# Forget gates as float32 matmuls in the four column quarters of the array, in place of a rounded split

## The chip, the cores and the metric

The kernel runs on all 8 cores of one Trainium2 chip. Each core computes 64 of the 512 tokens and exchanges nothing with the others. The time is that of the device, in microseconds, of the slowest core.

## The reference, cut to what matters

One layer of a decoder: a mixer of three kinds of attention heads, a cross-attention into 256 memory tokens, and a gated MLP, each followed by a layer norm. The change touches only the forget gates of the four "fox" heads:

```python
h = x @ w_in[l]                       # x: 512 x 1024; ff is 4 of its columns
fq, fk, fv, ff, dq, dk, dv, cq, ck, cv = jnp.split(h, split_points, axis=-1)
...
log_f = jax.nn.log_sigmoid(f_logit.astype(jnp.float32) + b_f.astype(jnp.float32))
c = jnp.cumsum(log_f, axis=1).transpose(0, 2, 1)
...
s = jnp.where(causal, s + cb[..., :, None] - c[..., None, :], NEG_INF)
```

So the gates are a product of x (512 x 1024) with a 1024 x 4 matrix, then a log-sigmoid and a running sum over the 512 tokens.

## The kernel before, in words

Each core holds x transposed, as 8 tiles of 128 features by 512 tokens (`x_raw`). Most products are made of rounded operands: ScalarE rounds a float32 tile to its high part (`x_hi` at L1269 in `round_tokens`, weights `w_hi` at L1240 in `round_strip`), and VectorE or GpSimd subtracts it from the original to get the low part (`x_lo` at L1606 in `low_tokens`; the weights' low halves `w_lo` at L1588 by VectorE or at L641, `split_low`, by GpSimd). A product is then three matmuls of type float32r: high with high, high with low, low with high.

The weights come as a stream of units, loaded by SyncE in their order. TensorE works through them in the order written out in its block: the four value units (`first_value_unit`, L701, into PSUM banks 0 to 3), the forget gates (`forget_logits`, L676, into bank 4), two key units (`whole_unit(4)` and `whole_unit(5)`, L721), then at L757 to L759 a wait for `gate_vec` 4 and the transpose of the last 66 forget sums, then the key units 6 and 7, and everything else.

The forget gates are 16 matmuls: for each of the 8 tiles k, the gates' weights `gate_w[:, k, :]` stand in the array, and `x_hi` and then `x_lo` stream through. `gate_w` has 36 columns: the high parts of the four gates in columns 0 to 3, zeros, and the low parts in columns 32 to 35, so that the result's rows 0 to 3 and 32 to 35 are to be added. VectorE zeroes `gate_w` at L1577, and `split_gates` fills it at L1616 and L1618, between its splits of x tiles 3 and 4.

When the last gate matmul is done (`ff_done`), this chain follows, each step waiting for the one before:

- VectorE, after its share of `keep_values(0)` (L1651): L1655 copies rows 32 to 35 from PSUM to SBUF, L1656 adds rows 0 to 3 and the bias, L1659 takes the absolute value (both of its operands are the same tile in SBUF).
- ScalarE: exp at L1289 and log at L1291.
- VectorE: L1662 combines two tiles in SBUF, L1665 is the scan over the tokens, which makes `gate_vec` 4.
- TensorE: the transpose at L758; ScalarE sends the sums to DRAM and reads them back, broadcast (L1295, L1297).

GpSimd's order is written out at L663 to L668: the low halves of units 2, 3 and 4 (L641), then `make_bias(0)` (L649, L651), which first waits for the tables' DMA (`tables_loaded`), the low half of unit 5, `make_bias(1)`, the low half of unit 6, a few constants (L656 to L661), the low half of unit 7. Unit 5 can't start on TensorE before its low half is made (`parts_wait`).

Of the kernel before, what the change touches and what calls it, by code (L numbers as in the profile page):

```python
# [22 lines left out]
F32 = mybir.dt.float32  # L23
F32R = mybir.dt.float32r
ALU = mybir.AluOpType
# [4 lines left out]
P = 128  # L30
# [4 lines left out]
FOX, DIFF, DIL = 4, 4, 8  # L35
# [12 lines left out]
KT = D // P  # L48
# [22 lines left out]
COL_BF = COL_DIFF_G + 1  # L71
COL_VALID = COL_BF + 1
COL_LAM = COL_VALID + 1
GATE_LO = 32
COL_ONES = COL_LAM + 4 * (HD // 2)
N_COLS = COL_ONES + NQ

# [215 lines left out]
def build_layer(nc, stream, x_window, x_query, mem_rows, mem_cols, params, gate_cols, tables, last_norm, gate_sums, out):  # L293
    ctx = ExitStack()

    def sb(name, shape, dt=F32, stack=ctx):
        return stack.enter_context(nc.sbuf_tensor(name, shape, dt))

    def sem(name):
        return ctx.enter_context(nc.semaphore(name))  # L300

    with ctx:
# [17 lines left out]
        forget_k = forget_rows[0:NQ, :].rearrange("p (h k) -> p h k", h=FOX)  # L320
        forget_q = sb("forget_q", [NQ, FOX])

        gate_w = sb("gate_w", [P, KT, GATE_LO + FOX], F32R)
        gate_raw = sb("gate_raw", [P, KT * FOX])
        prob_rows = sb("prob_rows", [P, 4 * SEQ])
        prob = prob_rows[0:NQ, :].rearrange("p (s k) -> p s k", s=4)
# [24 lines left out]
        x_raw = sb("x_raw", [P, KT, SEQ], F32, kv)  # L351
        x_hi = sb("x_hi", [P, KT, SEQ], F32R, kv)
        x_lo = sb("x_lo", [P, KT, SEQ], F32R, kv)
# [34 lines left out]
        fg = prob[0:FOX, :, :]  # L388

        ps = ctx.enter_context(nc.psum_tensor("ps", [P, 8, 512], F32))  # L390
# [33 lines left out]
        gates_loaded = sem("gates_loaded")  # L424
# [19 lines left out]
        q_hi_done = sem("q_hi_done")  # L444
        q_evac = sem("q_evac")
        ff_done = sem("ff_done")
        gate_w_split = sem("gate_w_split")
        gate_vec = sem("gate_vec")
        gate_act = sem("gate_act")
        forget_q_turned = sem("forget_q_turned")  # L450
# [217 lines left out]
                    make_constants()  # L668
        @block.tensor
        def _(pe):  # L670
            def forget_logits(t, k):


                if t == 0 and k == 0:
                    pe.wait_ge(gate_w_split, 3)
                mm = pe.matmul(ps[0:GATE_LO + FOX, 4, :], gate_w[:, k, :], (x_hi, x_lo)[t][:, k, :],  # L676
                               start=(k == 0 and t == 0), stop=(k == KT - 1 and t == 1))
                if k == KT - 1 and t == 1:
                    mm.then_inc(ff_done, 1)

            def warm_up(times, bank=7):
                for _ in range(times):
# [2 lines left out]
            def first_value_unit(n):  # L685

                hi, lo = part(True, n), part(False, n)
                for h in range(2):
                    k = 2 * n + h
                    cs = slice(h * 512, (h + 1) * 512)  # L690
                    for t, (w, x) in enumerate([(hi, x_hi), (lo, x_hi), (hi, x_lo)]):
                        if t == 0:
                            pe.wait_ge(x_hi_done, k + 1)
                        elif t == 2:
                            pe.wait_ge(x_lo_done, k + 1)
                        elif n < 2 and h == 0:
                            pe.wait_ge(first_half_lo[n], 1)
                        else:
                            parts_wait(pe, n)
                        for tok in range(TT):  # L700
                            mm = pe.matmul(ps[:, tok, :], x[:, k, tok * P:(tok + 1) * P], w[:, cs],  # L701
                                           start=(k == 0 and t == 0), stop=(k == KT - 1 and t == 2))
                mm.then_inc(split_used, 1)
# [43 lines left out]

            for n in range(4):
                first_value_unit(n)
            for k in range(KT):  # L750
                forget_logits(0, k)
                forget_logits(1, k)

            whole_unit(4)
            whole_unit(5)
# [2 lines left out]
            mm = pe.transpose(ps[0:NQ, 4, 0:FOX], fg[:, 2, Q0:SEQ], ident[0:FOX, 0:FOX])  # L758
# [217 lines left out]
            for k in range(KT):  # L976
                mm = pe.transpose(ps[0:NX, X1_BANKS[k // 4], (k % 4) * P:(k % 4 + 1) * P], x1[:, k, :], ident[:, :])
# [116 lines left out]
            def memory_output(n, piece):  # L1094

                i = split_index("mo", n)
                bank, first, width = MO_PIECES[piece]
                for t, (x, hi) in enumerate([(in_hi, True), (in_hi, False), (in_lo, True)]):
                    if t == 2 and n % 4 == 0 and piece == 0:
                        pe.wait_ge(mv_lo_done, n // 4 + 1)  # L1100
                    mm = pe.matmul(ps[0:NQ, bank, 0:width], x[:, n, 0:NQ], part(hi, i)[:, first:first + width],  # L1101
                                   start=False, stop=(n == KT - 1 and t == 2))
                return mm
# [12 lines left out]
            for n in range(KT - 2):  # L1116
# [3 lines left out]
                for piece in range(3):  # L1120
                    mm = memory_output(n, piece)
# [4 lines left out]
            for piece in range(3):  # L1126
                for n in (KT - 2, KT - 1):
                    parts_wait(pe, split_index("mo", n))
                    mm = memory_output(n, piece)
# [79 lines left out]
            for bank in MEAN_BANKS:  # L1209
                for h in range(2):  # L1210
                    pe.matmul(ps[OWN * h:OWN * (h + 1), bank, 0:2], ident[:, OWN * h:OWN * (h + 1)], eps_pair[:, :],
                              start=True, stop=False, skip_group_check=True)
# [7 lines left out]
            for bank in MEAN_BANKS:  # L1220
                for h in range(2):
                    mm = pe.matmul(ps[OWN * h:OWN * (h + 1), bank, 0:2], pair_mean[:, :], half_moments, start=False,
                                   stop=True, skip_group_check=True)
# [341 lines left out]
        def _(vec):  # L1565
            steps = [0]

            def chain(ins):

                steps[0] += 1  # L1570
                ins.then_inc(vec_step, 1)
                vec.wait_ge(vec_step, steps[0])
# [1 line left out]
            vec.memset(act_flat[:, KT * NQ:], 0.0).then_inc(spares_zeroed, 1)  # L1574
            vec.wait_ge(ident_made, 1)
            vec.tensor_copy(lift[:, :], ident[0:NQ, 0:NX])
            vec.memset(gate_w[:, :, :].bitcast(F32), 0.0).then_inc(gate_w_split, 1)  # L1577
            vec.memset(eps[:, :], LN_EPS).then_inc(ones_made, 1)
            vec.memset(head_ones[:, :], 0.0).then_inc(ones_made, 1)
            vec.wait_ge(ones_made, 2)  # L1580
# [23 lines left out]
            def low_tokens(k):  # L1604
                vec.wait_ge(x_hi_done, k + 1)
                vec.tensor_tensor(x_lo[:, k, :], x_raw[:, k, :], x_hi[:, k, :].bitcast(F32), ALU.subtract)\  # L1606
                    .then_inc(x_lo_done, 1)

            def split_gates():

                given = gate_raw[:, :].rearrange("p (k h) -> p k h", k=KT)
                vec.wait_ge(gates_loaded, 16)
                vec.wait_ge(gate_w_split, 1)
                vec.tensor_copy(gate_w[:, :, 0:FOX], given).then_inc(gate_w_split, 1)  # L1616
                vec.wait_ge(gate_w_split, 2)
                vec.tensor_tensor(gate_w[:, :, GATE_LO:], given, gate_w[:, :, 0:FOX].bitcast(F32), ALU.subtract)\  # L1618
                   .then_inc(gate_w_split, 1)

            for n in range(2):
                low_first_half(n)
                low_tokens(2 * n)
                low_second_half(n)
                low_tokens(2 * n + 1)
            split_gates()
            for k in range(KT // 2, KT):
                low_tokens(k)

# [22 lines left out]

            keep_values(0)
            vec.wait_ge(ff_done, 1)
            chain(vec.tensor_copy(fg[:, 1, :], ps[GATE_LO:GATE_LO + FOX, 4, :]))  # L1655
            vec.scalar_tensor_tensor(fg[:, 0, :], ps[0:FOX, 4, :], cols[0:FOX, COL_BF:COL_BF + 1], fg[:, 1, :], ALU.add,  # L1656
                                     ALU.add).then_inc(gate_vec, 1)
            vec.wait_ge(gate_vec, 1)
# [393 lines left out]
def build_program(nc):  # L2052
    def given(name, shape):
        return nc.dram_tensor(name, shape, F32, kind="ExternalInput").ap()

    stream = given("stream", [N_UNITS, P, STRIP])
    x_window = given("x_window", [KT, P, SEQ])
    x_query = given("x_query", [NQ, D])
    mem_rows = given("mem_rows", [P, MT, D])
    mem_cols = given("mem_cols", [P, KT, MEM])  # L2060
    params = given("params", [P, N_COLS])
    gate_cols = given("gate_cols", [P, KT * FOX])
    tables = given("tables", [NQ, 3, SEQ])
    last_norm = given("last_norm", [P, 2, D // 2])
    gate_sums = nc.dram_tensor("gate_sums", [FOX, SEQ], F32, kind="Internal").ap()
    out = nc.dram_tensor("out", [OWN, D], F32, kind="ExternalOutput").ap()
    build_layer(nc, stream, x_window, x_query, mem_rows, mem_cols, params, gate_cols, tables, last_norm, gate_sums, out)
# [105 lines left out]
```

## Time and profile before

| | |
|---|---|
| median of 3 runs | 312.32 us (311.87 to 312.81) |
| the profiled execution's own time | 313.62 us |
| its span on the slowest core, core 5 | 311.8 us |
| spans of the 8 cores | 308.3 to 311.8 us |
| TensorE busy, core 5 | 297.1 us, 95% |
| VectorE busy | 219.6 us, 70% |
| ScalarE busy | 176.6 us, 57% |
| GpSimd busy | 21.1 us, 7% |
| granted TensorE clock, all cores | 0.995 to 0.997 of full |

PE is TensorE, DVE is VectorE, ACT is ScalarE, POOL is GpSimd; PEld stands for TensorE's weight loads, which overlap its matmuls. All times are counted from the start of a core's span. L12 is line 12 of the kernel. A float32r matmul shows as one record, a float32 matmul as two. Matmuls are pipelined, so that the next starts before one has ended.

### The profile page before, as it was taken

To read this page: it belongs to the slowest core of one execution; us is meant where nothing else is said; L and a number is where in the kernel's file an instruction comes from. 1 tells how busy PE (TensorE), PEld (TensorE's weight loads), DVE (VectorE), ACT (ScalarE), POOL (GpSimd) and SP (SyncE) were. 2 spreads that over 40 slices of the span, in tenths; PEclk is the share of its full clock that TensorE was granted. 3 is DMA by queue.
4 is the path that set the end of the run, shared out by engine and by line. 5 is a ranking of instruction groups with operands and counts; after the bars stand their busy time and mean duration, and the time that the engine had idled before them with its cause. 6 is when DMAs were issued, how large, how long until landed. Compare 5 with 4: busy or idle time off the path is not lost.

```text
span 311.8 us, 4849 instructions; the slowest of 8 cores (308.3 to 311.8 us)
## 1 busy us (share of the span) xinstructions
PE 297.1 (95%) x1741; PEld 209.4 (67%) x1741; DVE 219.6 (70%) x438; ACT 176.6 (57%) x328; POOL 21.1 (7%) x21
## 2 busy tenths in 40 slices
PE   0999999999999999999999999999999999999992
PEld 0788688666767877655489999988565546454530
DVE  2763581987979748797834537798799999696423
ACT  3721422885556445557235457664799979494340
POOL 0143493000000000000000000000000000000000
PEclk9999999999999999999999999999999999999998
DMA  6738999999200032367999992999999999999901
GB/s 153 253 135 247 304 351 310 274 330 323 74 0 0 2 135 70 135 207 236 322 300 343 349 344 69 314 296 315 363 336 339 329 307 348 326 353 338 336 9 35
DMA packets 21463, 74.92 MB, mean 240 GB/s; under 512 B 2549, under 2 KB 2933, under 8 KB 21117
## 3 DMA queue, kind: packets, MB, share of 16 engines
q1 hardware_dynamic: 20618, 71.29, 69.2%
q10 hardware_dynamic: 821, 3.32, 3.4%
q8 instruction: 14, 0.23, 0.3%
q14 instruction: 10, 0.08, 0.1%
HBM read 74.32 MB, written 0.27 MB: 239 GB/s over the span
## 4 chain that ended last, share of the span: by engine, by line
PE 88%; ACT 5%; DMA 2%; issue 2%; DVE 1%; SPq 0%; ACTq 0%
PE ps L1160 15%; PE ps L721 14%; PE ps L701 8%; PE ps L735 7%; PE ps L1189 6%; PE ps L775 6%; PE ps L1001 5%; PE ps L1061 4%; PE ps L1101 4%; PE ps L813 3%; PE ps L1045 2%; PE ps L1012 2%; PE ps L911 2%; DMA x_raw<-x_window 2%; PE ps L921 2%
## 5 line engine op out<-in xcount | busy, mean ns | idle before, releaser
L1240 ACT ACTIVATE w_hi<-ring 128x1024 fp32r<-128x1024 f32 x49 | 51.3, 1057 | 24.1 <-DMA ring<-stream 14.6
L1588 DVE TENSOR_TENSOR w_lo<-ring,w_hi 128x1024 fp32r<-128x1024 f32 x43 | 51.8, 1217 | 2.8 <-ACT w_hi L1240 1.7
L721 PE MATMUL ps<-x_hi,w_hi 128*128 128x512 f32 x64 | 25.6, 399 | 0.0
L721 PE MATMUL ps<-x_hi,w_lo 128*128 128x512 f32 x64 | 25.0, 390 | 0.0
L721 PE MATMUL ps<-x_lo,w_hi 128*128 128x512 f32 x64 | 25.0, 390 | 0.0
L1517 ACT ACTIVATE bias_rows<-ps,cols 128x64 f32<-128x64 f32 x44 | 15.0, 402 | 10.2 <-PE ps L1169 10.2
L1321 ACT ACTIVATE prob_rows<-prob_rows,neg_max 66x512 f32<-66x512 f32 x20 | 14.4, 719 | 7.7 <-DVE neg_max L1721 7.7
L1160 PE MATMUL ps<-w_hi,in_hi 128*66 128x512 f32 x44 | 17.5, 398 | 0.4 <-ACT in_hi L1412 0.4
L1588 DVE TENSOR_TENSOR w_lo_last<-ring,w_hi_last 128x1024 fp32r<-128x1024 f32 x12 | 14.5, 1217 | 4.1 <-ACT w_hi_last L1240 4.1
L1160 PE MATMUL ps<-w_hi,in_lo 128*66 128x512 f32 x44 | 17.3, 393 | 0.0
L1160 PE MATMUL ps<-w_lo,in_hi 128*66 128x512 f32 x44 | 17.3, 393 | 0.0
L701 PE MATMUL ps<-w_hi,x_hi 128*128 128x512 f32 x32 | 9.5, 424 | 8.1 <-ACT x_hi L1269 8.1
L1995 DVE SCALAR_TENSOR_TENSOR bias_rows<-ps,cols,bias_rows 128x64 f32<-128x64 f32 x44 | 10.3, 274 | 8.7 <-ACT bias_rows L1517 8.7
L641 POOL TENSOR_TENSOR w_lo<-ring,w_hi 128x1024 fp32r<-128x1024 f32 x6 | 14.4, 2395 | 22.1 <-ACT w_hi L1240 22.1
L1645 DVE TENSOR_TENSOR k_lo<-ps,k_hi 128x512 fp32r<-128x512 f32 x8 | 5.5, 686 | 14.6 <-ACT k_hi L1246 14.6
L1721 DVE CUSTOM_DVE_ANT_0 prob_rows<-ps,bias_rows 66x512 f32<-66x512 f32 x20 | 13.0, 684 | 3.4 <-PE ps L813 1.4
L1240 ACT ACTIVATE w_hi_last<-ring 128x1024 fp32r<-128x1024 f32 x12 | 12.7, 1055 | 4.5 <-DMA ring<-stream 4.1
L1588 DVE TENSOR_TENSOR w_lo_more<-ring,w_hi_more 128x1024 fp32r<-128x1024 f32 x11 | 13.4, 1219 | 2.4 <-ACT w_hi_more L1240 2.4
L721 PEld LDWEIGHTS ps<-x_hi,w_hi 128*128 128x128 f32 x64 | 12.0, 188 | 2.9 <-issue 0.4
L721 PEld LDWEIGHTS ps<-x_lo,w_hi 128*128 128x128 f32 x64 | 12.0, 188 | 2.6
L1328 ACT ACTIVATE prob_t<-ps 128x264 f32<-128x264 f32 x16 | 5.6, 389 | 14.4 <-PE ps L832 14.4
L721 PEld LDWEIGHTS ps<-x_hi,w_lo 128*128 128x128 f32 x64 | 12.0, 188 | 2.3
(287 smaller groups left out, 728.6 us busy)
## 6 DMA issues: line engine op xcount, KB each, us to landing
ring<-stream SPq DMA_DIRECT2D x98, 512.0 KB, 13.9
extra<-stream SPq DMA_DIRECT2D x18, 512.0 KB, 13.8
prob_rows<-stream SPq DMA_DIRECT2D x6, 512.0 KB, 14.1
forget_rows<-stream SPq DMA_DIRECT2D x6, 512.0 KB, 14.0
x_raw<-x_window SPq DMA_DIRECT2D x8, 256.0 KB, 7.1
ring<-stream SPq DMA_DIRECT2D x4, 256.0 KB, 6.9
mem_t<-mem_cols ACTq DMA_DIRECT2D x1, 1024.0 KB, 9.0
mem_tok<-mem_rows ACTq DMA_DIRECT2D x1, 1024.0 KB, 13.1
```

The source lines that it names most:

```text
L641: pool.tensor_tensor(part(False, n), slot(u), part(True, n).bitcast(F32), ALU.subtract).then_inc(part_lo_pool, 1)
L701: mm = pe.matmul(ps[:, tok, :], x[:, k, tok * P:(tok + 1) * P], w[:, cs], start=(k == 0 and t == 0), stop=(k == KT - 1 and t == 2))
L721: mm = pe.matmul(ps[:, bank, :], w[:, rows], x[:, k, :], start=(k == 0 and t == 0), stop=(k == KT - 1 and t == 2))
L735: mm = pe.matmul(ps[:, tok, :], x[:, 2 * q + k, ts], w[:, cs], start=(q == 0 and k == 0 and t == 0), stop=(q == 3 and k == 1 and t == 2))
L775: mm = pe.matmul(ps[0:width, banks[h], :], x[:, n, 0:width], w[:, cs], start=(n == 0 and t == 0 and fresh), stop=(n == KT - 1 and t == 2))
L1001: mm = pe.matmul(ps[:, MEMQ_BANKS[j % 2], h * NQ:h * NQ + WIDE], slot(u)[:, c:c + P], act_flat[:, f * NQ:f * NQ + WIDE], start=(k == 0), s ...
L1160: mm = pe.matmul(ps[0:NQ, UP_BANKS[i % 2], :], x[:, k, 0:NQ], w[:, cs], start=(k == 0 and t == 0), stop=(k == KT - 1 and t == 2))
L1189: mm = pe.matmul(ps[OWN * h:OWN * (h + 1), DOWN_BANK, :], gated[:, i, :], slot(u)[:, 512 * h:512 * (h + 1)], start=False, stop=(i == FT - ...
L1240: act.activation(part(True, n), slot(u), ACT.Copy).then_inc(part_hi, 1)
L1321: act.activation(row, row, ACT.Exp, bias=neg_max[:, m:m + 1], scale=-1.0, accum_out=den[:, m:m + 1]).then_inc(exp_done, 1)
L1517: ins = act.activation(conv[:, i % 2, j, :], ps[:, UP_T_BANKS[g][i % 2], j % 2 * NQ + HALO:(j % 2 + 1) * NQ], ACT.Identity, bias=col(COL_C ...
L1588: vec.tensor_tensor(part(False, n), slot(u), part(True, n).bitcast(F32), ALU.subtract)\
```

## The change

`gate_w` and its split are gone. The gates' float32 weights as loaded (`gate_raw`, 4 columns for each tile k) and x as loaded (`x_raw`) are multiplied as float32. Tile k goes to the column quarter k mod 4 of the array: its result stands in rows 0, 32, 64 or 96 and the three after, so that each quarter sums two tiles. VectorE then adds the four quarters: a copy of the second, two additions for the third and fourth, and the first with the bias as before.

```diff
-        gate_w = sb("gate_w", [P, KT, GATE_LO + FOX], F32R)
...
-            def forget_logits(t, k):
-                if t == 0 and k == 0:
-                    pe.wait_ge(gate_w_split, 3)
-                mm = pe.matmul(ps[0:GATE_LO + FOX, 4, :], gate_w[:, k, :], (x_hi, x_lo)[t][:, k, :],
-                               start=(k == 0 and t == 0), stop=(k == KT - 1 and t == 1))
-                if k == KT - 1 and t == 1:
-                    mm.then_inc(ff_done, 1)
+            def forget_logits():
+                pe.wait_ge(gates_loaded, 16)
+                for k in range(KT):
+                    r = QUARTER * (k % 4)
+                    mm = pe.matmul(ps[r:r + FOX, 4, :], gate_raw[:, FOX * k:FOX * (k + 1)], x_raw[:, k, :],
+                                   start=(k < 4), stop=(k >= 4), skip_group_check=True)
+                mm.then_inc(ff_done, 1)
...
-            for k in range(KT):
-                forget_logits(0, k)
-                forget_logits(1, k)
+            forget_logits()
...
-            vec.memset(gate_w[:, :, :].bitcast(F32), 0.0).then_inc(gate_w_split, 1)
...
-            def split_gates():
-                given = gate_raw[:, :].rearrange("p (k h) -> p k h", k=KT)
-                vec.wait_ge(gates_loaded, 16)
-                vec.wait_ge(gate_w_split, 1)
-                vec.tensor_copy(gate_w[:, :, 0:FOX], given).then_inc(gate_w_split, 1)
-                vec.wait_ge(gate_w_split, 2)
-                vec.tensor_tensor(gate_w[:, :, GATE_LO:], given, gate_w[:, :, 0:FOX].bitcast(F32), ALU.subtract)\
-                   .then_inc(gate_w_split, 1)
...
-            split_gates()
...
             vec.wait_ge(ff_done, 1)
-            chain(vec.tensor_copy(fg[:, 1, :], ps[GATE_LO:GATE_LO + FOX, 4, :]))
+            chain(vec.tensor_copy(fg[:, 1, :], ps[QUARTER:QUARTER + FOX, 4, :]))
+            for r in (2 * QUARTER, 3 * QUARTER):
+                chain(vec.tensor_tensor(fg[:, 1, :], ps[r:r + FOX, 4, :], fg[:, 1, :], ALU.add))
             vec.scalar_tensor_tensor(fg[:, 0, :], ps[0:FOX, 4, :], cols[0:FOX, COL_BF:COL_BF + 1], fg[:, 1, :], ALU.add,
                                      ALU.add).then_inc(gate_vec, 1)
```

## Rows read from the trace of the kernel before

**Rows 1.** Spans and granted clock of the cores.

```profile
core 0: 310.0 us, clock 0.997
...
core 2: 308.3 us, clock 0.996
...
core 5: 311.8 us, clock 0.997
```

**Rows 2.** Chain of waits, core 5, 30 to 48 us: start, us, what.

```profile
32.36 3.69 PE ps L676 x16
36.06 10.90 PE ps L721 x48
46.96 0.12 PE ps L758
```

**Rows 3.** Timeline, VectorE of core 5: start, us, instruction, idle before.

```profile
36.09 0.68 DVE L1655 COPY prob_rows<-ps 4x512 f32<-4x512 f32 x1 [2.41 <-PE ps L676]
36.81 0.74 DVE L1656 SCALAR_TENSOR_TENSOR prob_rows<-ps,cols,prob_rows 4x512 f32<-4x512 f32 x1
37.58 3.04 DVE L1659 SCALAR_TENSOR_TENSOR prob_rows<-prob_rows 4x512 f32<-4x512 f32 x1
41.99 3.38 DVE L1662 SCALAR_TENSOR_TENSOR prob_rows<-prob_rows 4x512 f32<-4x512 f32 x1 [1.37 <-ACT prob_rows L1291]
45.41 1.21 DVE L1665 TENSOR_TENSOR_SCAN prob_rows<-prob_rows 4x512 f32<-4x512 f32 x1
```

**Rows 4.** Timeline: transpose of core 5, scan and transpose of cores 0 and 2.

```profile
46.89 0.19 PE L758 MATMUL ps<-ident,prob_rows 4*66 4x4 f32 x1
...
42.81 1.21 DVE L1665 TENSOR_TENSOR_SCAN prob_rows<-prob_rows 4x512 f32<-4x512 f32 x1
45.01 0.19 PE L758 MATMUL ps<-ident,prob_rows 4*66 4x4 f32 x1
...
40.18 1.21 DVE L1665 TENSOR_TENSOR_SCAN prob_rows<-prob_rows 4x512 f32<-4x512 f32 x1
43.31 0.19 PE L758 MATMUL ps<-ident,prob_rows 4*66 4x4 f32 x1
```

**Rows 5.** Timeline, GpSimd of core 5.

```profile
35.75 0.61 POOL L649 TENSOR_SCALAR bias_rows<-tab_rows 66x512 f32<-66x512 f32 x1 [5.00 <-DMA tab_rows<-tables]
36.45 1.28 POOL L651 TENSOR_TENSOR bias_rows<-bias_rows,tab_rows 66x512 f32<-66x512 f32 x1
37.70 2.39 POOL L641 TENSOR_TENSOR w_lo<-ring,w_hi 128x1024 fp32r<-128x1024 f32 x1
...
41.20 1.28 POOL L651 TENSOR_TENSOR bias_rows<-bias_rows,tab_rows 66x512 f32<-66x512 f32 x1
42.44 2.39 POOL L641 TENSOR_TENSOR w_lo<-ring,w_hi 128x1024 fp32r<-128x1024 f32 x1
```

**Rows 6.** Timeline, TensorE of core 5: float32 matmuls of 512 columns.

```profile
148.19 4.46 PE L911 MATMUL ps<-ring,tab_rows 128*68 128x512 f32 x10
...
249.80 0.40 PE L1160 MATMUL ps<-w_hi_last,in_lo 128*66 128x512 f32 x1
250.13 3.65 PE L1189 MATMUL ps<-ring,mem_q_flat 128*64 128x512 f32 x16
253.71 0.44 PE L1160 MATMUL ps<-w_hi_last,in_hi 128*66 128x512 f32 x1
```

**Rows 7.** Single lines of core 5: duration ns min/median/max, first and last start.

```profile
L911 PE MATMUL ps<-ring,tab_rows x16: 592/592/617, 145.3 to 152.1; 128*68 128x512 f32 x16
...
L676 PE MATMUL ps<-x_hi,gate_w x8: 387/394/398, 32.2 to 35.4; 128*36 128x512 f32 x8
```

**Rows 8.** Timeline, TensorE of core 5, cut off at 250.20 us.

```profile
250.13 0.65 PE L1189 MATMUL ps<-ring,mem_q_flat 128*64 128x512 f32 x2
```

**Rows 9.** Timeline, VectorE of core 5 at the start.

```profile
13.42 0.18 DVE L1616 CAST gate_w<-gate_raw 128x32 fp32r<-128x32 f32 x1
13.63 0.19 DVE L1618 TENSOR_TENSOR gate_w<-gate_raw,gate_w 128x32 fp32r<-128x32 f32 x1
15.05 2.48 DVE L1606 TENSOR_TENSOR x_lo<-x_raw,x_hi 128x512 fp32r<-128x512 f32 x1 [1.22 <-ACT x_hi L1269]
```

More of the change, by code:

```diff
@@ L73 @@
 COL_LAM = COL_VALID + 1
-GATE_LO = 32
+QUARTER = 32
 COL_ONES = COL_LAM + 4 * (HD // 2)
@@ L446, in build_layer @@
         ff_done = sem("ff_done")
-        gate_w_split = sem("gate_w_split")
         gate_vec = sem("gate_vec")
```

## The prediction

> **What bounds the kernel now.** I read the spans of all cores first, because the time is that of the slowest core. Core 5 needs 311.8 us, core 0 310.0 and core 2 308.3 [rows 1]. The profiled execution took 313.62 us, so 1.81 us lie around core 5's span; it stands 1.3 us above the median of the runs shown, 312.32. The page of the profile gives TensorE 95% of the span and 88% of the chain that ended last, so the question is what the change takes from TensorE's own time at its place and what then holds TensorE up. For that I read the chain of waits around the change on core 5: 16 gate matmuls for 3.69 us, 48 matmuls of weight units 4 and 5 for 10.90 us, then the transpose of the forget sums at L758 [rows 2]. TensorE is continuously busy there; it waits for nobody.
>
> The transpose, however, needs the result of a second chain that starts when the gate matmuls end: on VectorE L1655, L1656, L1659, on ScalarE exp and log, on VectorE L1662 and the scan L1665 [rows 3]. On core 5 the scan ends at 45.41 + 1.21 = 46.62 and the transpose starts at 46.89 [rows 3, 4]. So this chain has a slack of 0.27 us only. That is the place where what is saved ahead of it can be lost.
>
> Two steps of that chain are much longer than their work. L1659 lasts 3.04 us and L1662 3.38 us, though the two neighbours of the same shape last 0.68 and 0.74 [rows 3]. Both read two tiles (or one twice) in SBUF, and both stand beside a two-operand subtraction of GpSimd. L1659 ends at 40.62, 0.53 us after GpSimd's L641 has ended (37.70 + 2.39 = 40.09). L1662 ends at 45.37, 0.54 us after the next L641 has ended (42.44 + 2.39 = 44.83) [rows 3, 5]. L1656, which reads one operand from PSUM, runs unhindered beside GpSimd's L651. I read this as VectorE waiting for GpSimd: each of the two steps ends about 0.54 us after GpSimd's run of work, whenever it was issued. GpSimd's run in turn starts when the tables land (35.75), and TensorE has no part in that [rows 5].
>
> What follows the transpose is rigid: span less the transpose's start is 311.8 - 46.89 = 264.9 us on core 5, 310.0 - 45.01 = 265.0 on core 0 and 308.3 - 43.31 = 265.0 on core 2 [rows 1, 4]. A core that reaches L758 a microsecond earlier ends a microsecond earlier.
>
> **The change, part by part.**
>
> TensorE's gate matmuls. Removed are 16 rounded matmuls, 3.69 us [rows 2]. Added are 8 float32 ones. A float32 matmul of 512 columns shows as two passes. In the group L911 ten passes take 4.46 us from the first start to the last end, and one pass lasts 0.59 us; (4.46 - 0.59)/9 gives a step of 0.43 us, against 3.69/16 = 0.23 for a rounded matmul [rows 2, 6, 7]. So 8 matmuls are 16 passes. One after another they would need 16 x 0.43 = 6.88 us. The nearest row for passes in different columns of the array is L1189: 128*64 weights, two column halves, 8 matmuls in turns. Its 16 passes take 3.65 us in all, less 0.59 is 3.06, which is 7 steps of 0.43: eight slots with two passes each [rows 6]. The start of the group shows it too: the view cut off at 250.20 already holds two passes, both over within 0.65 us of 250.13, where one pass behind another would end at 250.13 + 0.43 + 0.59 [rows 8]. So the halves run fully side by side, and both passes of one half do not hold up the other. For four quarters no row of this kernel exists. The bounds are 4 slots, 1.72 us (all four side by side), and 16 slots, 6.88 us (none). I take 4, as the halves reach their full factor of two, at this very width and type. Entering and leaving the divided array costs a little: the first pass of L1189 starts 250.13 - 249.80 = 0.33 us after the last of L1160 where 0.23 is usual, and its eight slots (3.43) end 0.15 us short of the 253.71 - 250.13 = 3.58 to the next group's start [rows 6]. That is 0.10 + 0.15 = 0.25 us. Sum: 1.72 + 0.25 = 1.97 us instead of 3.69, TensorE gains 1.72 us up to here.
>
> The new operands. They are gate_raw and x_raw themselves. x_raw's tiles were on the chip before the last value unit, as their roundings had been; gate_raw was there by 13.42, when VectorE read it [rows 9]. The added wait costs nothing.
>
> VectorE's split of the gates. The copy and the subtraction at L1616 and L1618 (0.18 and 0.19 us) go away, and a memset of 128x288 at the start. VectorE's next instruction starts at 15.05 after an idle time of 1.22 us that ScalarE ends, so their 0.4 us lie in idle time [rows 9]. Worth nothing.
>
> VectorE's sums. L1655 and L1656 stay, two additions come between them, 4x512, one operand in PSUM. The nearest row is L1656, 0.74 us and 0.03 to the next [rows 3]; cheaper is hardly possible (L1655, a copy, has 0.68), dearer neither since GpSimd does not disturb this kind. Together 1.54 us. Now VectorE starts 15 x 0.23 + 0.39 + 0.03 = 3.87 us after the first gate matmul [rows 7]; then it is 0.15 (entering) + 3 x 0.43 + 0.59 + 0.03 = 2.06. On core 5 that is 36.09 - 1.81 = 34.28, and L1659 is issued at 34.28 + 0.72 + 3 x 0.77 = 37.3 instead of 37.58. This changes nothing behind it: GpSimd's L651 has been running since 36.45 and L641 follows at 37.70, so L1659 ends at 40.62 as now; likewise L1662 and the scan, at 46.62. The two additions are hidden behind GpSimd as long as L1659 is issued before 40.09, which leaves 2.8 us.
>
> Weight units 4 and 5. In the chain unit 4 begins at 36.06 and each unit takes 5.45, so TensorE would begin unit 5 at 36.06 - 1.72 + 5.45 = 39.8, but its low half is GpSimd's L641, ready at 40.09: a new wait of 0.3 us on core 5. Unit 5 then ends at about 45.6 [rows 2, 5]. What is late next is the scan, at 46.62, so this wait too costs nothing.
>
> **The sum.** The transpose starts at the later of TensorE's arrival (1.72 us earlier than now) and the scan's end plus the handover. The handover is at least 0.03 us (between VectorE's own steps) and at most 0.27 (core 5 now); I take the middle, 0.14. Gain of a core = the smaller of 1.72 and (slack - 0.14). Core 5: 0.27 - 0.14 = 0.13. Core 0: scan's end 44.02, transpose 45.01, slack 0.99, gain 0.85. Core 2: 41.39 and 43.31, slack 1.92, gain 1.72 [rows 3, 4]. Cores whose data landed late have the least slack. For the profiled execution this gives 313.62 - 0.13 = 313.5. In the median run the slowest core has its transpose at about 312.32 - 1.81 - 264.95 = 45.56, between core 0 (45.01) and core 5 (46.89). Interpolated, its slack is 0.99 - 0.72 x 0.55/1.88 = 0.78 and its gain 0.64. **Forecast 312.32 - 0.64 = 311.7 us.**
>
> **The rivals.**
>
> A, more of the gain arrives. If the slowest core of most runs has slack like core 2, the gain is up to 1.72: 310.6. For it: core 5's late start may belong to this one execution. Against it: late cores have little slack in all three cases read. With slack over 1.08 us it exceeds 0.94 us, which is 0.3%, about the least that a measurement can tell from no change.
>
> B, strict order in the array. If passes start only in program order and the two passes of a matmul are neighbours there, the second pass of one quarter shares a slot with the first pass of the next only: 9 slots, 3.87 + 0.25 = 4.12 us, 0.43 more than now. L1659 would be issued by 39.7, still ahead of 40.09, so the scan stays; time 312.32 + 0.43 = 312.75. The rows of L1189 speak against it, since nine slots there would be 3.87, not 3.43 us. The Trainium skill (TensorE: Matmul & The Clock Gate, Part 3: Packing small matmuls) says that matmuls start and end strictly in program order. By that rule the sum would be this rival's; L1189's rows agree with it only if the passes are interleaved in the program.
>
> C, slower: the quarters do not overlap at all. With 128*4 weights instead of 128*64 no row shows that they do. Then the gates take 6.88 + 0.25 = 7.13 us, TensorE is 3.4 us later, and L1659 is issued at about 42.5, into GpSimd's next run; L1659 then ends at 45.37, L1662 is issued 1.37 us later, and the scan ends at 48.5, or some 2.8 us later if one more subtraction of GpSimd catches L1662 first; TensorE arrives at 46.89 + 3.44 = 50.3. Time 312.32 + 3.44 = 315.8, or up to 316.8. It turns from gain to loss at 8 slots (3.44 + 0.25 = 3.69). This is also the case in which the change does not do what it says.
>
> **How the numbers follow.** The forecast, full overlap and a small gain: 0.53. A: 0.33. B (or two quarters at a time, which gives 8 slots and 312.3): 0.07. C: 0.07. Faster by over 0.3% is A, 0.33; within 0.3% is the forecast with B, 0.59, with some noise of B going over; slower is C and a little of that, 0.08. The range goes from A's 310.6 to B's 312.75, rounded to 312.8. It leaves out C.
>
> **What would show it.** In the changed profile: the gates' group with 16 passes in four slots, from first start to the start of the next unit about 2.0 us; L1655 about 2.1 us after the first gate matmul; two additions of 0.74; L1659 and L1662 still over 1.3 us and ending 0.54 us after an L641; TensorE waiting for the scan ahead of L758 on late cores, by up to 1.6 us; span less L758's start still 265.0. I am wrong if the gates take over 3.7 us, if L1659 gets in ahead of GpSimd, or if the remainder is not rigid.

## The result and the profile after

The changed kernel takes 311.62 us, the median of 22 runs (lowest 310.81), against 312.66 us for 22 runs of the kernel before. The ratio is 0.9966, with a 95% interval of 0.9950 to 0.9981, so it is faster by 1.06 us, clear of no change. On two other chips the same kernel gave 0.9942 (0.9919 to 0.9965) and 0.9971 (0.9948 to 0.9994). The forecast was 311.7 us, 0.64 us less than before. Five of the 44 executions took 329 to 356 us, with some cores at a lower granted clock (0.82 to 0.91 in the two of the changed kernel), and are left out of the ratio.

The profiled execution took 312.21 us, its slowest core, core 6, 310.3. The slowest core of the profile before had 311.8, but most of that difference is no gain: its first gate matmul started at 32.20 us and that of core 6 now at 30.72. So the two are compared by what lies behind that matmul. First the chain of waits of that core (start, us, what), which answers to [rows 2] and [rows 3]:

```profile
30.79 1.87 PE ps L675 x16
...
32.69 0.69 DVE prob_rows L1637
...
33.40 0.70 DVE prob_rows L1639
...
35.62 3.60 DVE prob_rows L1643
...
40.57 3.41 DVE prob_rows L1646
...
44.00 1.22 DVE prob_rows L1649
...
45.27 0.19 PE ps L754
```

The lines have moved: L675 are the gate matmuls, L1637 is the copy, L1639 the additions (the first is shown), L1640 the bias, L1643 is the absolute value, L1646 the combination, L1649 the scan, L754 the transpose. The reader is to see two things. The gates' piece is 1.87 us where it was 3.69. And behind it the chain no longer follows TensorE, as it did before ([rows 2]: gates, units 4 and 5, transpose). It follows VectorE, with ScalarE's exp and log between two of its steps, down to the scan.

The timeline of GpSimd on the same core, which answers to [rows 5], shows why two of VectorE's steps are so long. L639 is the subtraction for a unit's low half, L649 the second step of a bias:

```profile
35.01 1.29 POOL L649 TENSOR_TENSOR bias_rows<-bias_rows,tab_rows 66x512 f32<-66x512 f32 x1
36.27 2.40 POOL L639 TENSOR_TENSOR w_lo<-ring,w_hi 128x1024 fp32r<-128x1024 f32 x1
...
39.77 1.29 POOL L649 TENSOR_TENSOR bias_rows<-bias_rows,tab_rows 66x512 f32<-66x512 f32 x1
41.03 2.40 POOL L639 TENSOR_TENSOR w_lo<-ring,w_hi 128x1024 fp32r<-128x1024 f32 x1
```

L1643 ends at 39.22, 0.55 us after GpSimd's subtraction ends at 36.27 + 2.40 = 38.67; L1646 ends at 43.98, again 0.55 us after 41.03 + 2.40 = 43.43. That is the picture of [rows 3, 5].

TensorE on core 6, its timeline; the square bracket has the idle time before and who ended it:

```profile
30.72 1.90 PE L675 MATMUL ps<-x_raw,gate_raw 128*4 128x512 f32 x16
33.22 0.47 PE L719 MATMUL ps<-x_hi,w_hi 128*128 128x512 f32 x1 [0.60 <-ACT v_tok L1247]
...
45.27 0.19 PE L754 MATMUL ps<-ident,prob_rows 4*66 4x4 f32 x1 [0.80 <-DVE prob_rows L1649]
```

There are two waits that the kernel before did not have. The second is the foreseen one, for the scan. The first was not foreseen: unit 4 writes the PSUM bank from which ScalarE still copies the values (L1247). On this core the copy comes late, and the gate matmuls used to cover it. Here it costs nothing, as the scan is later still.

The same for all cores, taken from the traces and counted from each core's first gate matmul: before, all 8 cores started the transpose 14.68 to 14.69 us after it. After, four cores start it at 12.93 to 13.04, three at 13.83 to 13.94, and core 6 at 14.55. That is 1.76 to 0.14 us earlier, the least where GpSimd's tables landed latest. It is not quite the gain, because the first gate matmul itself now comes later behind the last matmul of the value units. TensorE before on core 5, then after on core 1, which waits for nothing here:

```profile
31.98 0.39 PE L701 MATMUL ps<-w_hi,x_lo 128*128 128x512 f32 x1
32.20 0.39 PE L676 MATMUL ps<-x_hi,gate_w 128*36 128x512 f32 x1
...
29.95 0.39 PE L699 MATMUL ps<-w_hi,x_lo 128*128 128x512 f32 x1
30.27 0.61 PE L675 MATMUL ps<-x_raw,gate_raw 128*4 128x512 f32 x4
...
32.10 0.50 PE L719 MATMUL ps<-x_hi,w_hi 128*128 128x512 f32 x1
32.43 0.40 PE L719 MATMUL ps<-x_hi,w_lo 128*128 128x512 f32 x1
...
43.20 0.19 PE L754 MATMUL ps<-ident,prob_rows 4*66 4x4 f32 x1
```

From the last value matmul to the transpose it was 46.89 - 31.98 = 14.91 us [rows 4], and is 43.20 - 29.95 = 13.25 on core 1. So 0.09 us goes off each number, and the cores gain between 1.66 and 0.05 us. What follows the transpose is still 265.0 to 265.1 us on every core.

### The profile page after: what moved, and what is told of

The parts are those of the page before. It is cut to its first block, busy times and chain, and to the rows that moved or that the text cites. A ratio compares the mean times of both kernels' runs of the same rounds, so it can differ in the third digit from the quotient of the medians.

```text
span 310.3 us, 4847 instructions; the slowest of 8 cores (306.8 to 310.3 us)
## 1 busy us (share of the span) xinstructions
PE 296.5 (96%) x1741; PEld 208.3 (67%) x1741; DVE 221.2 (71%) x437; ACT 176.7 (57%) x328; POOL 21.2 (7%) x21
## 4 chain that ended last, share of the span: by engine, by line
PE 85%; ACT 6%; DVE 5%; issue 2%; DMA 1%; DVEq 0%; SPq 0%; ACTq 0%
PE ps L1156 15%; PE ps L719 11%; PE ps L699 8%; PE ps L733 7%; PE ps L1185 6%; PE ps L771 6%; PE ps L997 5%; PE ps L1057 4%; PE ps L1097 4%; PE ps L809 3%; PE ps L1041 2%; PE ps L1008 2%; PE ps L907 2%; PE ps L917 2%; PE ps L853 2%
## 5 line engine op out<-in xcount | busy, mean ns | idle before, releaser
L639 POOL TENSOR_TENSOR w_lo<-ring,w_hi 128x1024 fp32r<-128x1024 f32 x6 | 14.4, 2404 | 19.5 <-ACT w_hi L1236 15.4
```

The costliest lines, as they stand in the source:

```text
L639: pool.tensor_tensor(part(False, n), slot(u), part(True, n).bitcast(F32), ALU.subtract).then_inc(part_lo_pool, 1)
```

## The experiments

The runs one_quarter, two_more, psum_operand and bias_late are of one chip, two_quarters, free_after and free_before of a second, no_sums and values_and_bias of a third; the ratio is to the kernel before on the same chip. The last two columns count from the first gate matmul.

| run | edit | ratio (95%) | to unit 4 | to the transpose, 8 cores |
|---|---|---|---|---|
| one_quarter | no quarters | 1.0110 (1.0081 to 1.0139) | 6.96 | 18.09 |
| two_quarters | two quarters | one run | 3.53 | 14.66 |
| two_more | two copies more | 0.9990 (0.9963 to 1.0017) | 1.83 to 2.38 | 13.28 to 15.55 |
| no_sums | no additions | one run | 1.83 | 12.93 to 13.63 |
| psum_operand | values in PSUM | 0.9970 (0.9944 to 0.9997) | 1.83 | 12.93 to 12.96, core 4 14.34 |
| bias_late | GpSimd's biases last | 0.9935 (0.9909 to 0.9960) | 1.83 to 2.45 | 12.93 to 13.53 |
| values_and_bias | the same, values' copy first | 0.9948 (0.9919 to 0.9977) | 1.83 | 12.93 |
| free_after | all three edits | 0.9939 (0.9915 to 0.9962) | 1.83 | 12.93 |
| free_before | all three, kernel before | 0.9990 (0.9970 to 1.0010) | 3.69 | 14.69 |

**How many quarters work side by side.**

```diff
-                    r = QUARTER * (k % 4)
+                    r = 0                          # one_quarter
+                    r = 2 * QUARTER * (k % 2)      # two_quarters
```

with the start and stop flags and VectorE's sums to match.

> All 8 float32 gate matmuls in quarter 0, one sum, so VectorE has one step in place of four (bias added straight from PSUM). Theory (a quarter's passes follow one another at 0.43 us): the gates take 16 x 0.43 + 0.1 = 7.0 us instead of 1.83 in the changed kernel, and the kernel is 3.3 us slower than before (ratio 1.010 to 1.012). Rival (the float32 matmuls of 4 columns are fast by themselves and the quarters don't matter): gates about 2 us, time as the changed kernel's.

> The changed kernel with the tiles by turns in quarters 0 and 2 only, and one copy in place of copy and two additions. Theory (passes in different quarters run side by side, those in one quarter one behind another at 0.43 us): 8 slots, first gate matmul to the first of unit 4 about 3.55 us, against 1.83 with four quarters and 6.96 with one. Rival (strict order of the passes): 9 slots, 3.98 us.

Chain of waits of one_quarter, core 1, then of two_quarters, core 0:

```profile
30.40 6.96 PE ps L675 x16
37.36 11.13 PE ps L719 x48
```

```profile
30.63 3.53 PE ps L675 x16
34.16 11.13 PE ps L719 x48
```

16, 8 and 4 slots of 0.43 us are 6.88, 3.44 and 1.72 us; measured are 6.96, 3.53 and 1.83. So a slot costs the same whichever number of quarters works in it. What is left over, 0.1 us, is one part of entering and leaving the divided array. A second part stands ahead of the group (0.32 us from the value matmul before it, instead of 0.22 to 0.23), a third behind it (the second matmul of unit 4 comes 0.33 us after the first, instead of 0.24). Together they make 0.3 us. Strict order with the two passes of a matmul as neighbours, rival B, would give 9 slots for two quarters, and is out. In which order the passes stand in the program, no profile shows, so it stays open whether they were interleaved there or overtook each other. One quarter alone makes the kernel slower than before by 1.1%. With two, all transposes stand at 14.66 us, practically where they stood before (14.69): the whole gain comes from the third and fourth quarter. The timeline of core 6 of the changed kernel, up to 31.1 us, shows the first four passes at once, which answers to [rows 8]:

```profile
30.72 0.61 PE L675 MATMUL ps<-x_raw,gate_raw 128*4 128x512 f32 x4
```

The Trainium skill (TensorE: Matmul & The Clock Gate, Part 3: Packing small matmuls) gives the span of packed matmuls as that of one plus about 4 ns for each further tile. For four tiles that makes 0.59 + 3 x 0.004 = 0.60 us, an estimate; the trace has 0.61, close to it.

**Whether VectorE waits for GpSimd.**

```diff
-            vec.scalar_tensor_tensor(fg[:, 0, :], ps[0:FOX, 4, :], ...
+            vec.scalar_tensor_tensor(ps[0:FOX, 4, :], ps[0:FOX, 4, :], ...
+            vec.tensor_copy(fg[:, 0, :], ps[0:FOX, 4, :]).then_inc(gates_copied, 1)
+            vec.wait_ge(gates_copied, 1)
-            vec.scalar_tensor_tensor(fg[:, 1, :], fg[:, 0, :], -1.0, fg[:, 0, :], ALU.mult, ALU.max)
+            vec.scalar_tensor_tensor(fg[:, 1, :], ps[0:FOX, 4, :], -1.0, fg[:, 0, :], ALU.mult, ALU.max)
...
-            vec.scalar_tensor_tensor(fg[:, 3, :], fg[:, 0, :], 0.0, fg[:, 1, :], ALU.min, ALU.subtract)
+            vec.scalar_tensor_tensor(ps[0:FOX, 4, :], ps[0:FOX, 4, :], 0.0, fg[:, 1, :], ALU.min, ALU.subtract)
```

and the scan reads the PSUM rows.

> The changed kernel with the gates' values kept in PSUM, so that absolute value, the combination after the log and the scan read only one operand from SBUF; one more copy of 0.7 us. Theory (VectorE waits for GpSimd when both read two operands in SBUF): absolute value and combination last 0.7 to 0.8 us each although GpSimd's subtractions run beside them, the scan is over about 9.8 us after the first gate matmul, TensorE no longer waits ahead of the transpose, and the kernel is 1.2 to 1.8 us faster than before (ratio 0.994 to 0.996), 0.2 to 0.7 us better than the changed kernel. Rival (these steps are long for themselves, or wait for something else): they keep 2 to 3.5 us each, and the time is the changed kernel's or up to 0.7 us more.

Timeline of VectorE and of GpSimd on core 0 of psum_operand, absolute value (L1646), combination and scan:

```profile
34.82 0.68 DVE L1646 SCALAR_TENSOR_TENSOR prob_rows<-ps,prob_rows 4x512 f32<-4x512 f32 x1
36.86 0.69 DVE L1649 SCALAR_TENSOR_TENSOR ps<-ps,prob_rows 4x512 f32<-4x512 f32 x1 [1.36 <-ACT prob_rows L1288]
37.58 1.21 DVE L1652 TENSOR_TENSOR_SCAN prob_rows<-ps,prob_rows 4x512 f32<-4x512 f32 x1
...
33.99 2.40 POOL L640 TENSOR_TENSOR w_lo<-ring,w_hi 128x1024 fp32r<-128x1024 f32 x1
36.48 0.62 POOL L648 TENSOR_SCALAR bias_rows<-tab_rows 66x512 f32<-66x512 f32 x1
37.18 1.29 POOL L650 TENSOR_TENSOR bias_rows<-bias_rows,tab_rows 66x512 f32<-66x512 f32 x1
```

The absolute value runs from 34.82 to 35.50 in the middle of GpSimd's subtraction (33.99 to 36.39), in 0.68 us. With two operands from SBUF it lasted 1.0 to 3.6 us in the changed kernel. So the long steps were waits for GpSimd, and reading two operands from SBUF is what exposes them to it. GpSimd gains as well: its bias step L648 has 0.62 us instead of the 0.94 it has beside such a step. The scan ends 9.6 us after the first gate matmul on seven cores, and TensorE doesn't wait for it. The time, 0.9970, missed the expected 0.994 to 0.996, though the interval reaches into it. In the profiled execution three other things were late. On the slowest core, core 4, the tables landed 4.30 us after the first gate matmul, so that the low half of unit 5 came 1.1 us late, and at 275 us TensorE waited 0.9 us for work that hung on the weights' stream. And on every core the end came late: 3.2 to 3.8 us behind VectorE's last instruction, instead of 2.9 to 3.3 in the profiles of all other kernels but free_after. On core 0 the last store of the output landed 2.9 us after its issue, instead of 2.3 in the changed kernel. Why, no run shows; free_before, which also keeps the values in PSUM, does not have it (3.0 to 3.2). That these three make up the median is not shown. TensorE's waits on core 4:

```profile
PE ps L720 <- POOL w_lo L640: 1.1, 1, 1.1
PE ps L1166 <- ACT tab_rows L1505: 1.0, 2, 0.9
```

**Whether the additions are hidden.**

```diff
             for r in (2 * QUARTER, 3 * QUARTER):
+                chain(vec.tensor_copy(fg[:, 2, :], ps[r:r + FOX, 4, :]))   # two_more
                 chain(vec.tensor_tensor(fg[:, 1, :], ps[r:r + FOX, 4, :], fg[:, 1, :], ALU.add))
```

In no_sums the loop is left out.

> The changed kernel with two more dependent copies of 4x512 from PSUM between the additions, 1.42 us on VectorE's chain, results unused. Theory (the sums are hidden behind GpSimd): the absolute value is issued 1.4 us later but ends where it did, 0.54 us behind the same subtraction, and the time is the changed kernel's, ratio 0.9966. Rival (the additions are on the path): 1.4 us slower than the changed kernel, ratio 1.001.

> The changed kernel without VectorE's two additions: the sums of quarters 2 and 3 are left out of the gates. Theory (the additions are hidden): the absolute value is issued 1.44 us earlier, 3.46 us after the first gate matmul instead of 4.90, but wherever that is after GpSimd's first two-operand step has begun it ends 0.54 us behind GpSimd's subtraction as before, and the scan's end, the wait and the span are the changed kernel's. On a core where it is issued before that step begins, it lasts 0.7 us, and the scan can end earlier. Rival (the additions are on the path): the transpose comes 1.4 us earlier on the cores where TensorE waited.

VectorE's absolute value, and GpSimd's steps around it, of two_more on core 2 and on core 0:

```profile
37.95 1.09 DVE L1644 SCALAR_TENSOR_TENSOR prob_rows<-prob_rows 4x512 f32<-4x512 f32 x1
...
35.41 2.40 POOL L639 TENSOR_TENSOR w_lo<-ring,w_hi 128x1024 fp32r<-128x1024 f32 x1
...
35.97 4.06 DVE L1644 SCALAR_TENSOR_TENSOR prob_rows<-prob_rows 4x512 f32<-4x512 f32 x1
...
32.66 2.40 POOL L639 TENSOR_TENSOR w_lo<-ring,w_hi 128x1024 fp32r<-128x1024 f32 x1
...
35.84 1.29 POOL L649 TENSOR_TENSOR bias_rows<-bias_rows,tab_rows 66x512 f32<-66x512 f32 x1
37.09 2.40 POOL L639 TENSOR_TENSOR w_lo<-ring,w_hi 128x1024 fp32r<-128x1024 f32 x1
```

Neither theory held for two_more as it was put. On core 2 the step is issued 0.14 us after the subtraction's end, meets only a one-operand step, and no time is lost. On core 0 it comes 0.91 us after the end of the first subtraction and waits through the whole next run, until 39.49 + 0.54. TensorE then waits 2.6 us for the scan there. So the cover is real but has an edge, and on five of the eight cores two more copies push the step over it. The time, 0.9990 (0.9963 to 1.0017), does not tell the two theories' numbers apart; the traces do. In the changed kernel as it is, the step is issued 4.90 us after the first gate matmul. In its first profile that is 0.49 (core 4) to 3.05 us (core 6) ahead of the edge, the end of GpSimd's first subtraction.

In no_sums the step is issued 3.46 us after the first gate matmul, as expected. On core 1 it lasts 3.81 us and ends 0.54 us after the subtraction (35.15 + 2.41), and the scan ends 13.28 us after the first gate matmul, 10.90 us after GpSimd's first bias step starts. In the changed kernel core 6 has 14.49 - 3.60 = 10.89. On seven cores that interval is the same within 0.02 us. On core 2 the step gets in before GpSimd's run and lasts 0.68 us, and GpSimd waits instead: its L649 has 1.69 us, not 1.29. The scan is over early there, at 9.93 us, but the transpose still starts at 13.38, 0.45 us late: the low half of unit 5, which GpSimd makes next, came late in its turn. VectorE's absolute value on core 1, and GpSimd's subtraction:

```profile
34.29 3.81 DVE L1641 SCALAR_TENSOR_TENSOR prob_rows<-prob_rows 4x512 f32<-4x512 f32 x1
...
35.15 2.41 POOL L639 TENSOR_TENSOR w_lo<-ring,w_hi 128x1024 fp32r<-128x1024 f32 x1
```

So on seven of eight cores the scan's end hangs on GpSimd's clock alone, with the additions or without.

**Whether the tables' landing fixes the scan.** In bias_late GpSimd makes its biases and constants after unit 7's low half. In values_and_bias, ScalarE's `keep_values(0)` (its copy of the values out of PSUM) stands ahead of `round_strip(6)` as well.

```diff
             for n in range(2, FIRST_Q):
                 split_low(n)
-                if n in (4, 5):
-                    make_bias(n - 4)
-                if n == 6:
-                    make_constants()
+            for s in range(2):
+                make_bias(s)
+            make_constants()
...
-            round_strip(6)
             keep_values(0)
+            round_strip(6)
```

> The changed kernel with GpSimd's two biases and constants moved behind the low half of unit 7, so that GpSimd doesn't stand waiting for the tables. Theory (GpSimd's run of work, started by the tables' landing, fixes the scan's end): the run starts earlier, absolute value and combination end at other places than 0.54 us behind the second and third subtraction, the scan ends 1 to 3 us earlier, and TensorE's wait ahead of the transpose goes; what stays is its wait for ScalarE's copy of the values. Ratio to before 0.994 to 0.997. Rival (the tables' landing has no part in it): scan's end against the gates as in the changed kernel, ratio 0.9966.

> The changed kernel with two of the three edits, the order alone: GpSimd's biases and constants last, ScalarE's copy of the values ahead of its rounding of unit 6. Nothing is kept in PSUM. Theory: TensorE reaches the transpose 12.9 us after its first gate matmul on every core and waits nowhere in between; 0.5 to 0.9 us less than the changed kernel on the core that starts latest, ratio to before 0.9930 to 0.9950. Rival: the latest core's time is set elsewhere, and it is equal to the changed kernel.

> The changed kernel as the yardstick of this call. Ratio to before between the two seen so far, 0.9942 and 0.9966.

On all 8 cores of values_and_bias the transpose starts 12.93 us after the first gate matmul, and in bias_late on six of the eight; cores 2 and 4 there are at 13.43 and 13.53, which is the wait for the values' copy. TensorE's waits of bias_late, core 2:

```profile
PE ps L718 <- ACT v_tok L1246: 0.5, 1, 0.5
```

The scan ends 1.4 to 3.0 us before the transposes instead of holding them up. The times: 0.9935 for bias_late on its chip, and 0.9948 for values_and_bias beside 0.9971 for the changed kernel on the same chip (after_third). Bias_late lies a little below its expected range, after_third a little above its own. The intervals overlap, so that these versions beat the changed kernel is seen in the traces and not proved by the times.

**The gain with nothing in its way.**

> The changed kernel once more, as the yardstick for the others of this call. Theory: TensorE gives back 1.86 us at the gates (1.83 instead of 3.69) and the core that starts latest loses 0.5 to 0.9 of it ahead of the transpose, so ratio to before 0.9960 to 0.9980.

> The kernel before with every cover of the forget chain taken off that was found: the gates' values kept in PSUM, GpSimd's biases and constants behind unit 7's low half, ScalarE's copy of the values ahead of its rounding of unit 6. Theory (TensorE paced the kernel before, its slack of 0.3 to 1.9 us at the transpose was unused): the scan ends over 2 us before TensorE arrives, and the time is the kernel before's, ratio 0.998 to 1.001. Rival (the chain already cost the kernel before something): up to 0.5 us faster.

> The same three edits on the changed kernel. Theory: TensorE waits neither for the values' copy nor for unit 5's low half nor for the scan, every core has its transpose 12.9 us after its first gate matmul, and the whole 1.8 us arrives: ratio to before 0.9935 to 0.9955, and 1.5 to 2.0 us less than the free kernel before. Rival (the saving at the gates is lost in a later place as well): no more than 1.1 us under the free kernel before.

Chain of waits of free_after, core 0:

```profile
30.98 1.83 PE ps L675 x16
32.81 11.10 PE ps L719 x48
43.92 0.12 PE ps L754
```

It is the chain of [rows 2] again, all on TensorE, with 1.83 in the place of 3.69. Free_before has its transposes at 14.69 on all cores and the kernel before's time (0.9990): the kernel before lost nothing to the scan. Free_after has 12.93 on all cores and 0.9939. Between the two lie 1.66 us in the traces (14.69 - 12.93, less the 0.1 us ahead of the first gate matmul) and 1.45 us between the medians (1.6 by the ratios), each time known to 0.2%; free_after's late end, as in psum_operand (3.2 to 3.8 us behind VectorE's last instruction), stands against it. On this chip the changed kernel itself came to 0.9942, below what was expected of it and as good as free_after; the loss at the transpose that its trace shows (0.0 to 0.73 us) did not stand out from the spread of the runs.

## Why the prediction held, and where it missed

**TensorE's gate matmuls.** Right in kind and nearly in size. Four slots of 0.43 us, as extrapolated from two halves. Entering and leaving was sized at 0.25 us and measures 0.3, in three nearly equal parts: ahead of the group, in it, and behind it. The group alone is 1.86 us shorter (1.83 instead of 3.69), the number that the expectation for after_again takes; up to the transpose TensorE gives back 1.66 us, where 1.72 was predicted.

**VectorE's sums.** Two additions of 0.70 us instead of 0.74. The absolute value is issued 4.90 us after the first gate matmul (5.10 predicted). They are hidden, as said, but "which leaves 2.8 us" was the slack of core 5 alone, whose tables landed late. On cores whose tables land early the edge is much closer; two_more showed that. The two long steps were to last over 1.3 us each; the absolute value has only 1.03 and 1.27 on cores 4 and 1, as the subtraction ends early there, and ends 0.55 us behind it all the same.

**GpSimd fixes the scan.** Right: shown by psum_operand, no_sums and bias_late.

**The new waits.** The one for unit 5's low half, 0.3 us for core 5, is 0.13 us at most (core 2). The one for the scan is 0.88 us at most, where up to 1.6 was allowed for. A third was missed: unit 4 waits for ScalarE's copy of the values, which the longer gates had covered. On core 6 the scan makes the transpose 14.55 - 12.93 = 1.62 us late, and TensorE stands still for it in three places: 0.67 at the copy, 0.08 at the low half and the remaining 0.87 at the scan. Alone, the copy's wait costs 0.5 to 0.6 us, as in bias_late; in the changed kernel it lies ahead of a scan that is later.

**The sum.** The smallest gain of a core was put at 0.13 and is 0.05 on core 6, the largest at 1.72 and is 1.66. The handover from scan to transpose was 0.14 in the sum and is 0.05. The term that was mis-sized is the slack of the slowest core in the median run, interpolated from two cores of one execution: 0.78 us, for a gain of 0.64, where 1.06 was measured. The interval of the ratio allows 0.6 to 1.6 us, so 0.64 is low but not excluded. How much slack the slowest core has in a run without a profile can't be read. In the three profiled executions of the changed kernel core 6 (the slowest), core 0 (the last to start) and core 0 (the slowest) gained 0.05, 0.97 and 0.20 us, and many of the others the full 1.66. Two things are luck. That 311.7 and 311.62 lie so close: the kernel before came to 312.66 in the comparison, not to the 312.32 that the forecast starts from, and with 312.66 the same gain gives 312.0. And the place among the rivals: 1.06 us is 0.34%, just over the border of 0.3% that the prediction drew. It falls where rival A stands, which had a chance of 0.33, and not within 0.3%, which had 0.59.

**The remainder** was rigid, 265.0 us, in the two profiles of the first comparison. On the other chips single cores had more, up to 269.2 us, through waits of TensorE for ScalarE some 232 us behind the transpose. Core 3 of after_again, where it was worst:

```profile
276.77 0.68 PE L1165 MATMUL ps<-ident,tab_rows 66*128 66x66 f32 x4 [2.38 <-ACT tab_rows L1504]
277.21 0.67 PE L1156 MATMUL ps<-w_hi_more,in_hi 128*66 128x512 f32 x1
277.68 0.63 PE L1156 MATMUL ps<-w_lo_more,in_hi 128*66 128x512 f32 x1
278.11 0.63 PE L1156 MATMUL ps<-w_hi_more,in_lo 128*66 128x512 f32 x1
```

TensorE had stood idle for 2.38 us. Behind that its matmuls follow each other at 0.43 us instead of 0.23, and its granted clock from 276.7 to 279.0 us is 0.53, about the lower of its two levels (1.2 of 2.4 GHz). Such waits are a source of spread and, as far as the runs show, no effect of the change: free_before has the old gates, and remainders of up to 266.3 us.

**Rivals B and C** are out: C's price was right (3.44 us; in one_quarter the transpose is 18.09 - 14.69 + 0.09 = 3.49 us late, and the medians, 317.11 and 313.65, lie 3.46 apart), but the quarters do work side by side, all four of them.

## What to carry to other kernels

Before a stretch of matmuls is shortened, list what else runs beside it and is awaited behind it: here a chain on VectorE and a copy on ScalarE, both covered by the old length, and look up each one's end on every core, since the slack differed by 1.7 us between cores. Measure the shortened stretch from the last instruction ahead of it to the first one behind it that matters: part of what the divided array costs lay outside the group. A step that lasts much longer than a neighbour of its shape, and ends at a fixed distance from another engine's step, may be a wait (here it was), and work put ahead of it is free only up to that engine's next step. Here the float32 matmuls were worth their two slow passes only with more than two quarters at work: with two they took as long as the rounded matmuls.

## What was not expected of the hardware

The hold between VectorE and GpSimd goes both ways. A VectorE step with two SBUF operands that gets in first makes GpSimd's two-operand step wait (1.69 instead of 1.29 us), and GpSimd's one-operand bias step, too, has 0.94 instead of 0.62 us beside it. One operand from PSUM was enough to be free of it, for the elementwise steps as for the scan: beside the scan from SBUF GpSimd's step took 2.08 us (no_sums, core 2), beside the one from PSUM 1.29.
